# Another interleaving of the expert units in a mixture-of-experts decoder kernel: nine small units first, then one small to two large

## The edit

`SMALL_AT` has the small units at steps 0 to 8 and then at every third step (10, 13, ... 49), then 50 and 52 to 55; before, they stood at 0 to 6 and then at about two steps in five. The number of small and large units is the same, 28 each. Expert 5 (small) is gathered at steps 2 to 5 and expert 1 (large) at steps 5 to 8, the other way round than before. The five high places are given to raw chunks up to chunk 44 rather than 26; the turned places and the last one are still returned at 27.

```diff
-RETURN = 27
+RETURN, HIGH_RETURN = 27, 45
...
-        while ((slot >= HIGH_AT and c >= RETURN) or (HIGH_AT > slot > NRAW and c >= LEAVE)
+        while ((slot >= TURNED_AT and c >= RETURN) or (TURNED_AT > slot >= HIGH_AT and c >= HIGH_RETURN) or (HIGH_AT > slot > NRAW and c >= LEAVE)
                or (slot == NRAW and c >= EXPERTS * PER_ITEM)):
...
-SMALL_AT = (0, 1, 2, 3, 4, 5, 6, 9, 11, 14, 16, 19, 21, 24,
-            26, 29, 31, 34, 36, 39, 42, 44, 47, 50, 52, 53, 54, 55)
+SMALL_AT = (*range(9), *range(10, 50, 3), 50, *range(52, 56))
...
-PREPS = (0, 1, 5, 2, 6, 3, 7, 4)
+PREPS = (0, 5, 1, 2, 6, 3, 7, 4)
 PREP_OF = {i: p for p, i in enumerate(PREPS)}
-PREP_AT = {i: (n, n + 1, n + 2, n + 3) for i, n in {1: 2, 5: 5, 2: 10, 6: 18, 3: 23, 7: 30, 4: 35}.items()}
+PREP_AT = {i: (n, n + 1, n + 2, n + 3) for i, n in {5: 2, 1: 5, 2: 10, 6: 18, 3: 23, 7: 30, 4: 35}.items()}
```

## The computation

```python
EXPERT_FF, N_EXPERTS, TOP_K = 3584, 8, 2
logits = (xt @ w_router + b_router).astype(jnp.float32)
top_val, top_idx = lax.top_k(logits, TOP_K)
gates = jax.nn.softmax(top_val, axis=-1)
...
def run_block(args):                 # up to 128 tokens of one expert
    tok, e = args
    xb = x_pad[tok]
    hb = jax.nn.silu(xb @ w1[e]) * (xb @ w3[e])
    return hb @ w2[e]
```

## The kernel as it stood

| | |
|---|---|
| time, median of 3 (range) | 1386.06 us (1385.8 to 1387.69) |
| profiled execution's own time | 1386.74 us |
| its span in the profile | 1385.0 us |
| TensorE busy | 1363.1 us (98%) |
| VectorE, ScalarE busy | 899.6 us (65%), 672.2 us (49%) |
| read from HBM | 496.12 MB, 361 GB/s over the span |
| chain that ended last | TensorE 95%, VectorE 2%, DMA 2%, ScalarE 1% |

### Its profile

How to read it: one execution, slowest core, us unless ns; L and a number is a source line. 1 busy time by engine, 2 the same in 40 slices (tenths; PEclk the granted TensorE clock), 3 DMA queues, 4 the chain that set the end, 5 groups by cost and what they waited for, 6 DMA issues and landing times.

```text
span 1385.0 us, 18463 instructions
## 1 busy us (share of the span) xinstructions
PE 1363.1 (98%) x7396; PEld 1034.6 (75%) x7396; DVE 899.6 (65%) x1087; ACT 672.2 (49%) x773; POOL 54.3 (4%) x125
## 2 busy tenths in 40 slices
PE   9999999999999999999999999999999999999995
PEld 6788879878789888557777677777677777777762
DVE  6899979978778765116566575657574665668513
ACT  2773563533468444026365554555463645546311
POOL 6000000000000000100000000000000000000020
PEclk9999999999999999999999999999999999999998
DMA  9948849989554579999999999999999999999995
GB/s 367 418 178 329 327 143 394 397 325 360 187 209 152 226 284 414 368 396 420 421 421 410 422 422 421 419 406 422 421 420 407 420 397 411 423 421 421 420 421 218
DMA packets 72862, 500.56 MB, mean 361 GB/s; under 512 B 8512, under 2 KB 8640, under 8 KB 15298
## 3 DMA queue, kind: packets, MB, share of 16 engines
q1 hardware_dynamic: 69986, 490.91, 87.7%
q0 software_dynamic: 2784, 8.41, 1.6%
HBM read 496.12 MB, written 4.21 MB: 361 GB/s over the span
## 4 chain that ended last, share of the span: by engine, by line
PE 95%; DVE 2%; DMA 2%; ACT 1%; issue 0%; POOL 0%; DVEq 0%; ACTq 0%; POOLq 0%
PE ps L2089 21%; PE ps L2091 21%; PE ps L2090 21%; PE ps L2609 20%; PE ps L2151 2%; PE ps L2589 2%; PE ps L2650 2%; DMA raw<-in_moe_w_dram 2%; PE ps L2315 1%; PE ps L2298 1%; DVE lo L1372 0%; ACT hi L844 0%; PE ps L2305 0%; PE ps L2452 0%; PE ps L2159 0%
## 5 line engine op out<-in xcount | busy, mean ns | idle before, releaser
L1400 DVE TENSOR_TENSOR lo<-raw,hi 128x2048 fp32r<-128x2048 f32 x138 | 311.4, 2287 | 86.6 <-ACT hi L861 86.5
L2089 PE MATMUL ps<-hi,hT_hi 128*128 128x512 f32 (+3 forms) x912 | 355.2, 390 | 3.0 <-DVE hT_lo L1426 1.9
L2091 PE MATMUL ps<-hi,hT_lo 128*128 128x512 f32 (+3 forms) x912 | 349.0, 383 | 0.0
L2090 PE MATMUL ps<-lo,hT_hi 128*128 128x512 f32 (+2 forms) x844 | 322.2, 382 | 0.0
L861 ACT ACTIVATE hi<-raw 128x2048 fp32r<-128x2048 f32 x138 | 257.3, 1915 | 3.7 <-DMA raw<-in_moe_w_dram 3.7
L2089 PEld LDWEIGHTS ps<-hi,hT_hi 128*128 128x128 f32 x912 | 171.3, 188 | 45.7 <-issue 12.5
L2091 PEld LDWEIGHTS ps<-hi,hT_lo 128*128 128x128 f32 x912 | 171.2, 188 | 32.7
L1372 DVE TENSOR_TENSOR lo<-raw,hi 128x2048 fp32r<-128x2048 f32 (+3 forms) x82 | 174.5, 2143 | 26.8 <-ACT hi L844 25.5
L2090 PEld LDWEIGHTS ps<-lo,hT_hi 128*128 128x128 f32 x844 | 158.7, 188 | 27.5
L2089 PE MATMUL ps<-hi,bT_hi 128*128 128x512 f32 (+2 forms) x416 | 163.9, 394 | 0.0
L2609 PE MATMUL ps<-raw,bT_first 128*64 128x256 f32 (+1 forms) x1048 | 159.3, 453 | 4.3 <-DMA raw<-in_moe_w_dram 4.3
(11 more groups left out here) (369 smaller groups left out, 1263.4 us busy)
## 6 DMA issues: line engine op xcount, KB each, us to landing
raw<-in_moe_w_dram SPq DMA_DIRECT2D x275, 1024.0 KB, 9.3
r<-in_moe_w_dram SPq DMA_DIRECT2D x52, 1024.0 KB, 9.5
raw<-in_w_ada_dram SPq DMA_DIRECT2D x40, 1024.0 KB, 7.0
raw<-in_w_fd_dram SPq DMA_DIRECT2D x11, 1024.0 KB, 7.4
raw<-in_w_ga_dram SPq DMA_DIRECT2D x8, 1024.0 KB, 5.8
raw<-in_w_gb_dram SPq DMA_DIRECT2D x8, 1024.0 KB, 5.8
raw<-in_w_ab_dram SPq DMA_DIRECT2D x8, 1024.0 KB, 6.0
raw<-in_w_fg_dram SPq DMA_DIRECT2D x8, 1024.0 KB, 7.5
```

Source lines behind the costliest of these rows:

```text
L1400: dve.tensor_tensor(low_of(r), raw_of(r), high_of(s).bitcast(f32), ALU.subtract).then_inc(raw_done, 1)
L2089: pe.matmul(o, wh, mh, start=first, stop=False)
L2090: pe.matmul(o, wh, ml, start=False, stop=False)
L2091: return pe.matmul(o, wl, mh, start=False, stop=last)
```

## Timing with the edit

The kernel needs nearly the same time, 0.17% more.

The kernel with the change takes 1388.19 us (median of 20 runs) against 1386.29 us for the kernel before on the same chip (20 runs): ratio 1.0017, 95% interval 1.0011 to 1.0023. It is slower, by 1.9 us between the medians, or 2.4 us by the ratio. Its profiled span is 1388.0 us against 1385.0 us.

What follows compares the result with a forecast made beforehand. The prediction took transfers and TensorE to bound the kernel almost equally where the change acts. About half of a closed 3.8 us hole was to be kept: 1386.1 - 1.9, about 1384.2 us, range 1379.5 to 1389.5.

Steps and rivals of the forecast that it cites:

- The hole of 3.8 us between 560 and 600: From 560 to 600 us, where the ring shrinks at chunk 27, 3.8 us without transfer should close with high places kept longer.
- About half of that: Of the 3.8 us gained by the transfers, about half was counted as reaching the end, 1.9 us off the time.
- Up to step 39 both orders have done equally many small units, so TensorE arrives there no earlier: At step 39, equal small-unit counts were to keep TensorE from arriving earlier, so a queue 3.8 us ahead runs dry.
- A short queue from 1100 to 1160: From 1100 to 1160 us TensorE frees places late; rate 409 GB/s, a chunk landing 8.0 us after issue.
- The slower way that was named: Expert 1's gather ends at step 8; TensorE idling 5 us at step 9 would give near 1389; slower by over 0.2%: 0.22.
- nearly wait at step 9: At step 9, after nine small units that use chunks faster than they come, TensorE was expected to nearly wait.
- the stated range: For the whole kernel, a time from 1379.5 to 1389.5 us.
- the likeliest of the three outcomes: For the whole kernel's time: within 0.2%, chance 0.42, against faster by over 0.2% at 0.36 and slower at 0.22.
- the sum: For the whole kernel, 1386.1 - 1.9, about 1384.2 us.

## Review

### Why the prediction was wrong: the late small units, one step later, leave the transfer queue short of work

The forecast was 1384.2 us, 1.9 us faster; the kernel took 1388.19 us against 1386.29. The kernel slowed by 0.17% (interval 0.11 to 0.23%) because the change moves the small units of steps 36, 39 and 42 to 37, 40 and 43. That move, made alone in the kernel before, took 1387.82 us against 1386.28 (ratio 1.0013, 1.0004 to 1.0022). With the change's whole spacing from step 34 on, and nothing else of it, the ratio was 1.0021 (1.0012 to 1.0030). With the whole change except this late part it was 1.0001 (0.9992 to 1.0010). So the late spacing makes the loss, and this move most of it; whether the small units of 44 and 47, which the change moves to 46 and 49, add a little is not resolved (alone 1.0006, 0.9997 to 1.0015).

The path runs like this. TensorE is shown without idle time in these stretches in either kernel, and waits for no chunk there, so it passes a step as soon as the work ahead of it allows. The two w1 chunks of a small unit take it about 3.7 us, those of a large one 5.5 us. With a large unit at step 36 instead of a small one, TensorE reaches the turn of step 37 (the small transposes of the result of step 37, which it makes behind the first two chunks of step 38) at 1112.98 us instead of 1110.24, and is 2.5 to 2.8 us late at the turns of steps 35 to 42. Each transfer waits for TensorE to free the place of the chunk twelve before it, so the issues are late too, by 0.7 to 4.5 us for chunks 226 to 273: chunk 228 was issued at 1084.3 us instead of 1080.9 and landed 6.8 us after issue instead of 10.7. There the queue ran short of work. The rate was 391 GB/s against 411 from 1080 to 1120, and 401 against 409 behind it. By chunk 264 the landings were 2.8 us behind, and the last chunk came 3.0 us late, which is the difference of the two spans. TensorE itself was only 0.9 us behind at step 54; it met the late chunks in the last two steps and waited there for 6.1 us instead of 4.3. Another transfer also falls earlier in the new order, the writing of a finished expert's rows (at 1156.6 us instead of 1170.7), but it is not the cause: chunk 240 had already landed 4.3 us late at 1125.7.

Point by point:

- The hole of 3.8 us between 560 and 600 would close: right. The rate there went from 381 to 423 GB/s, and the landings were 4.2 us ahead by 816 us.
- About half of that would be kept: wrong, none was. The lead in landings was 3.6 us at 917 us, 1.5 at 1020, and gone by 1101. With the high places kept longer as the only change (to chunk 35, the latest that the old order allows), the ratio was 0.9996 (0.9987 to 1.0005); the transfers lost most of their lead again at 640 to 680 (397 GB/s instead of 420), where the issues still came at TensorE's times. With the rest of the change and the hole back in place (371 GB/s) the ratio was 1.0016 (1.0007 to 1.0025), no worse than with the hole closed. A hole in the transfers ahead of a stretch paced by TensorE cost nothing here that these runs resolve.
- "Up to step 39 both orders have done equally many small units, so TensorE arrives there no earlier": this is the step that failed. Ahead of step 39 either order has done 19 small units, and the sentence is true as it stands. But it was used as if TensorE arrived no later either. Behind steps 36, 39 and 42 the new order is a small unit short, and TensorE was 2.5 to 2.8 us late at the turns of steps 35 to 42. The prediction had seen that the queue is short there, and bounded the harm at the lost lead; fed later still, the queue lost 3 us more than the lead.
- A short queue from 1100 to 1160 was the right place to look, and a delay of TensorE there does arrive at the end nearly undiminished (with the small units of 36, 39 and 42 alone moved, 2.5 us late at the last chunk for 2.4 to 2.7 us at the turns of those steps).
- The slower way that was named, TensorE idling 5 us for expert 1's gather at step 9, did not happen. That its price, a time near 1389, lies close to the measured one is luck. Nor did TensorE nearly wait at step 9, as was expected: the first chunk of that step landed at 641.5 us and was used up at 657.5. At step 9 it was 10.5 us ahead of the kernel before, since it had done two more small units, and at step 34, with equal counts, 0.4 us behind it.
- The measured time lies in the stated range, and within 0.2%, the likeliest of the three outcomes; but the first is owed to the width of the range, and the time moved the other way than the sum said.
- How large TensorE's delay is matters less here than where it falls. Late by 3.6 to 3.9 us only in steps 44 to 48, with the small units of 44 and 47 moved to 46 and 49, the kernel took 1386.49 us against 1386.28 (ratio 1.0006, 0.9997 to 1.0015), and the last chunk landed 0.3 us earlier than in the kernel before. In those steps chunks of the kernel before landed 8 to 12 us after issue, so there was time to give, though not for nothing: the rate fell to 414 GB/s against 422 from 1200 to 1240.

What stays open: why one chunk is late where the queue is short, and its neighbour, or the same chunk in another kernel, is not. Chunk 240 was issued about 2.5 us ahead of the landing before it in three kernels. It came 5.25 us behind that landing with the change, 4.0 us with the small units of 36, 39 and 42 alone moved, and 2.5 us, with nothing lost, with the whole change except its late part. That the late spacing makes the loss is shown by the runs; which chunk takes it is not.

### What to carry to other kernels

Where an engine and the transfers are both full on average, compare two orders by the time at which each buffer is freed, step by step, and not by counts at a few steps: in this kernel the transfers' time was lost where the distance from issue to landing is shortest, and a delay of the engine counted there and hardly elsewhere. Transfer time gained ahead of such a stretch brought nothing, and a hole there cost nothing, as long as the engine that frees the buffers did not move. So place the cheap units where the queue is shortest, and look for spare issue-to-landing time before moving them away from it.

### What the runs showed of the hardware

A DMA share near 1.00 does not mean full transfers: with the change, 1120 to 1160 has share 1.00 at 401 GB/s and 1160 to 1200 has 1.01 at 421 GB/s. The rate tells of the short queue, the share hardly does. The Trainium skill, "HBM Reference", section "Specifications (TRN2)", says that a core streaming alone reaches about 425 GB/s, bounded by its 16 DMA engines; the 421 GB/s of the full stretches agree.

A queue lost time before it was empty, and more the shorter it was. Over the profiles of the eight kernels of this case, chunks 40 to 321, each chunk's landing came later than the full queue's 2.48 us behind the one before it, on average by 0.75 us where the chunk was issued 2 to 3 us ahead of that landing (24 chunks), by 0.27 us at 3 to 4 us (96), 0.10 at 4 to 5 (204), 0.05 at 5 to 7 (923) and 0.02 at 7 us and more (1009). These are averages with large single jumps: with the high places alone kept longer, chunk 62, issued 2.9 us ahead, landed 5.05 us behind the one before.

A single late landing is not yet lost transfer time. With the whole change except its late part, chunk 57 was issued 10.3 us ahead and landed 4.05 us behind the one before, while the rate from 645 to 665 us stayed at 419 GB/s. So a loss has to be read from the rate, or from many landings.
